# Hybrid decoder trunk on 8 cores: attention's loads on ScalarE's queue, output weights split during the output products, the first inversion in seven beats

## The chip, the cores and the metric

The kernel runs on all 8 cores of one Trainium2 chip. Every core runs the same program on its own part of the sequence; they share nothing during the run. The metric is the device time of the slowest core in microseconds (us). Engines are named as in the profile: PE is TensorE's matrix multiply, PEld its weight load, DVE is VectorE, ACT is ScalarE, POOL is GpSimd, SP is SyncE, which here only issues DMAs. DMAs are issued from two queues, that of SP and that of ACT, and all of them run on the core's 16 DMA engines.

## The reference, cut to what matters

One layer over x of shape (1, 2048, 1024), float32:

```python
h = rms_norm(x, norm_pre); proj = h @ w_in                      # 1024 -> 8712 columns
y_a = gdn_branch(...)         # gated DeltaNet: conv 4, chunked delta rule, 4 heads of 128
y_b = diff_attn_branch(...)   # two softmax maps per head, ALiBi, 4 heads of 128
y_c = short_conv_branch(...)  # B * conv3(C * x)
merged = sum(sigmoid(gate_b) * (y_b @ w_branch[b]) for b in 3 branches)   # 1024 wide
x = x + rms_norm(merged @ w_out, norm_post)
```

Two parts of it carry the change. The delta rule needs, for each chunk, the inverse of a unit lower triangular matrix. The last products are `branches @ w_branch` and `merged @ w_out`.

## The kernel before

Each core owns 256 rows of the output (two tiles of 128) and computes keys and values of the whole prefix for itself. A float32 product is made of three products: each operand is split into a high part (a copy by ACT) and a low part (the difference, by POOL or DVE), and `mm3` multiplies high by high, low by high and high by low (lines 975 to 977).

**Stage 1, projections (0 to 424 us).** 16 column units of `w_full` over the 2048 rows, in blocks of 512 rows. The last 8 units (attention's keys K, then its values V) are 32 blocks called beats. Beside each beat run pieces of the delta rule's preparation: Gram matrices (beats 2 to 17; PE's Gram matrix of a beat waits for `chunk_low` of DVE two chunks before it, which DVE does at the start of the same beat), and two inversions of 32x32 blocks on DVE. `INV_FROM, INV_BEATS = (13, 20), (6, 8)` says that inversion 0 runs over the 6 beats 13 to 18 and inversion 1 over the 8 beats 20 to 27; `inverse_groups` (line 166) shares the 31 rows out over the beats by a cost that grows with the square of the row. SP loads their input (`load_blocks`, line 676, four DMAs `inv_L<-low_all` at L683) and stores the results (`store_inverse`, L688 and L691, two DMAs `diag`). Both wait: `load_blocks(1)` for the lower triangles of all chunks and for the end of inversion 0, and inversion 1 starts by clearing `inv_Tt`, which waits for the stores of inversion 0 (`inverse_start`, line 1914). The last stores of inversion 1 are waited for by DVE's copy `xo_lo` (L1972) in beat 31, without which no own block starts.

**Stage 2, delta rule (424 to 660 us).** 16 chunks and a step after them. PE fills its waits with "own blocks": products of the core's own 256 rows with 56 column units `w_own`, 24 matmuls each. An own block o needs its weights loaded by SP (`load_own`, L629, issued when own block o-4 is done), copied by ACT (`own_high`), lowered by POOL (`own_low`, L856).

**Stage 3, attention (660 to 807 us).** 8 items: 4 heads times two row tiles. PE computes scores, ACT exponentials, PE transposes and weighs the values. Each head needs its keys `k_in` (1 MB twice, each into 64 partitions) and values `v_in` (1 MB); queries `q_in` come in two parts, head 0 (256 KB twice) and heads 1 to 3 (768 KB twice). SP issues all of these between its other work: after the chunk 15 loads head 0's queries, head 0's keys and then the queries of heads 1 to 3 (L646, L651, L646), after the delta rule's end (`delta_over`) head 0's values and head 1's keys (L655, L651). PE's scores of head 1 wait for head 1's keys and for the queries of heads 1 to 3.

**Stage 4, branch and output products (807 to 877 us).** 24 units (8 feature tiles d times 3 branches) of 12 matmuls. The weights of unit n go `load_wb` (SP, L796) to `wb_high` (ACT) to `wb_low` (POOL, L856), in 8 slots; each unit's result is gated by DVE, three of them are summed to `merged`, which ACT and DVE split (`merged_high`, `merged_low`). SP loads the first half of the output weights before attention ends (L812), ACT issues the second half from `wo_high` (L1717). ACT splits one output weight tile per d (`wo_high`), DVE one per d (`out_low`, L1756, 128x1024). The output products are 96 matmuls of 512 columns: row tile 0 for d 0 to 6, both halves, then d 7, then row tile 1. Then squares, root, scale and store.

PE runs its program in the order it is written; every wait stands in that order, and so it is for the other engines and both queues.

Of the kernel before, what the change touches and what calls it, by code (L numbers as in the profile page):

```python
# [31 lines left out]
KT = D // P  # L32
# [68 lines left out]
INV_FROM, INV_BEATS = (13, 20), (6, 8)  # L101
# [26 lines left out]
WO_EARLY = KT // 2  # L128
# [61 lines left out]
def build(nc, x_pieces, x_own, consts_in, vecs_in, w_full, w_ab_in, w_own, alibi_in, a_log, dt_bias, lam_vecs,  # L190
          norm_post, w_branch, w_out, out):
    with ExitStack() as ctx:
# [289 lines left out]
        M = {n: sem("m_" + n) for n in ("wo_hi", "wo_lo", "y_hi", "y_lo", "wb_hi", "wb_lo", "mm",  # L482
# [6 lines left out]
        wo_ld = [(s, 0) for s in sems("wo_ld", 2)] + [(s, 32 * H // 2) for s in k_ld]  # L489
        last_ld = sem("last_ld")  # L490
# [56 lines left out]
        def early_over(e):  # L547

            e.wait_ge(C["Tt"], TILES)
            e.wait_ge(C["k_dec"], TILES)  # L550
            e.wait_ge(C["v_beta"], TILES)
            e.wait_ge(Q["sums"], 2 * OWN_TILES)
            e.wait_ge(Q["decays"], OWN_TILES)
            e.wait_ge(Q["decayed"], 2 * OWN_TILES)
            for n in range(2):
                e.wait_ge(qa_st[n], 16 * H // 2)

# [16 lines left out]
        def _(sp):  # L574
# [67 lines left out]

            def load_queries(first, end, loaded):

                for half in range(2):
                    sp.dma_start(q_in[half * QK_DIM:(half + 1) * QK_DIM, first:end].rearrange("c h m t r -> c (h m) (t r)"),  # L646
                                 q_parts[first:end].rearrange("h (m c) t r -> c (h m) (t r)", m=MAPS)).then_inc(loaded, 16)

            def load_keys(h):
                for part in range(2):  # L650
                    sp.dma_start(k_in[h % 2][part * QK_DIM:(part + 1) * QK_DIM, :, :], k_parts[part, h].rearrange(  # L651
                        "(m c) r -> c m r", m=MAPS)).then_inc(k_ld[h % 2], 16)

            def load_values(h):
                sp.dma_start(v_in[:, :], v_saved[h]).then_inc(A["v_ld"], 16)  # L655
# [110 lines left out]
            for c in range(TILES + 1):  # L766
# [5 lines left out]
                if c == TILES - 1:  # L772
# [12 lines left out]

            def load_wb(n):
# [6 lines left out]
                elif n < WB_SLOTS:  # L793
# [3 lines left out]
                             ).then_inc(wb_ld[n % WB_SLOTS][0], 16)  # L797

# [7 lines left out]
            for j in range(-1, ITEMS + 1):  # L806
                if j == ITEMS - 1:
                    for n in range(FIRST_WBS):
                        load_wb(n)
                    sp.wait_ge(A["turn"], turns_to_probs(ITEMS - 2))  # L810
                    for d in range(WO_EARLY):
                        sp.dma_start(wo_raw[:, d, :], w_out[:, d, :]).then_inc(wo_ld[d][0], 16)  # L812
# [8 lines left out]
                h, t = j // OWN_TILES, j % OWN_TILES  # L821
                if t == 0 and 0 <= h < H - 1:

                    sp.wait_ge(A["turned"], turns_to_values(h))
                    load_values(h + 1)
                if t == 1 and 0 <= h < H - 2:
                    sp.wait_ge(A["score"], scores_before(j + 1))
                    load_keys(h + 2)
# [13 lines left out]

            sp.wait_ge(A["y"], H)
# [10 lines left out]
        def _(pool):  # L854
# [113 lines left out]
            for n in range(len(UNITS)):  # L968
                wb_low(n)

        @block.tensor
        def _(pe):
# [344 lines left out]
            for n, (d, b) in enumerate(UNITS):  # L1317
                w = n % WB_SLOTS
                pe.wait_ge(M["wb_lo"], n + 1)
# [14 lines left out]

            for nb in range(2):
                for d in range(KT - 1):
                    pe.wait_ge(M["lo"], d + 1)
                    pe.wait_ge(M["wo_lo"], d + 1)
                    out_part(0, nb, d)
            pe.wait_ge(M["lo"], KT)  # L1340
            pe.wait_ge(M["wo_lo"], KT)
            for nb in range(2):
                out_part(0, nb, KT - 1).then_inc(M["out_mm"], 1)
            pe.wait_ge(M["gated"], 3 * KT)
            for nb in range(2):
                for d in range(KT):
# [4 lines left out]
        def _(act):  # L1351
# [204 lines left out]
            for c in range(TILES + 1):  # L1556
# [113 lines left out]
            delta_over(act)  # L1670
            for o in att_owns(-1):
# [5 lines left out]
            for j in range(ITEMS + 1):  # L1677
# [24 lines left out]
                if t == 0 and 0 < h < H:  # L1702
                    take_values(h, late)
                if t == 0 and h:
# [7 lines left out]
            def wo_high(d):  # L1712
                loaded, before = wo_ld[d % WO_EARLY]
                act.wait_ge(loaded, before + 16 * (d // WO_EARLY + 1))
                f(wo_hi[:, d, :], wo_raw[:, d, :], ACT.Copy).then_inc(M["wo_hi"], 1)
                if d + WO_EARLY < KT:
                    act.dma_start(wo_raw[:, d + WO_EARLY, :], w_out[:, d + WO_EARLY, :]).then_inc(loaded, 16)  # L1717

# [10 lines left out]
            wo_high(0)  # L1729
            gate(1)  # L1730
            for d in range(2, KT):
# [22 lines left out]
        def _(dve):  # L1754
# [437 lines left out]
            for n, (d, b) in enumerate(UNITS):  # L2192
                g = gated[d % 2]
                if n == len(UNITS) - 1:
                    merged_low(KT - 2)
                    out_low(KT - 2)
# [6 lines left out]
                dve.wait_ge(M["gated"], n + 1)  # L2203
                if b == BRANCH_ORDER[1]:
# [85 lines left out]
```

## Time and profile before

| | us |
|---|---|
| time, median of 3 runs | 882.32 (880.84 to 885.07) |
| the profiled execution's own time | 883.97 |
| its span on the slowest core, core 7 | 882.1 |
| spans of the eight cores | 866.5 to 882.1 |
| PE busy | 824.2 (93%) |
| DVE busy | 500.9 (57%) |
| ACT busy | 354.0 (40%) |
| POOL busy | 384.0 (44%) |

The span runs from the first to the last instruction of a core. The own time is that of the same execution from outside; it is 1.9 us longer than the span of its slowest core. All rows below are of core 7 unless they say otherwise. The windows view gives for a stretch the time each engine was busy, the granted share of PE's clock (1.00 is 2.4 GHz, 0.50 is 1.2 GHz), and how busy the DMA engines were.

### The profile page before, as it was taken

The page shows a single profiled execution, that of the slowest core. Times are in us where ns is not written, and L with a number is a line of the kernel's source. Part 1 is how long each engine was busy: PE and PEld are TensorE (multiplying, and loading weights), DVE is VectorE, ACT ScalarE, POOL GpSimd, SP SyncE. Part 2 cuts the span into 40 slices and gives each one's busy share as a digit, 9 for nine tenths or more (in the row PEclk, how much of TensorE's full clock was granted, in tenths as well). Part 3 has the DMA queues.
Part 4 walks back from the last instruction along what each step waited for, and adds up shares of the span by engine and source line. Part 5 has one row for each costly group of instructions (what it writes and reads, how often), then busy time and mean ns, then how long its engine had stood idle before and what let it go on. Part 6 is the DMA issues. An engine that isn't in the chain of part 4 may idle for free.

```text
span 882.1 us, 13733 instructions; the slowest of 8 cores (866.5 to 882.1 us)
## 1 busy us (share of the span) xinstructions
PE 824.2 (93%) x5193; PEld 720.2 (82%) x5193; DVE 500.9 (57%) x936; ACT 354.0 (40%) x676; POOL 384.0 (44%) x226
## 2 busy tenths in 40 slices
PE   4999999999998979999999999999995899999887
PEld 2677888888887867878889999998994799989785
DVE  4883958566221289398723345546324756554792
ACT  5761213111565544201141434144324565656641
POOL 3781210220443433012367756666545666534740
PEclk9999999999999989999999999999997999999899
DMA  7421321124798976733796678666688676619931
GB/s 205 156 96 48 120 72 72 72 78 114 179 239 207 250 213 178 157 117 107 193 253 200 170 199 220 177 162 192 189 190 256 198 162 177 194 38 271 308 131 48
DMA packets 113905, 145.71 MB, mean 165 GB/s; under 512 B 32240, under 2 KB 80560, under 8 KB 110384
## 3 DMA queue, kind: packets, MB, share of 16 engines
q1 hardware_dynamic: 105120, 121.73, 50.6%
q10 hardware_dynamic: 8720, 23.11, 8.2%
q8 instruction: 42, 0.69, 0.4%
q14 instruction: 23, 0.19, 0.1%
HBM read 108.08 MB, written 36.73 MB: 164 GB/s over the span
## 4 chain that ended last, share of the span: by engine, by line
PE 67%; DMA 12%; DVE 10%; SPq 4%; issue 3%; ACT 2%; POOL 1%; DVEq 0%; ACTq 0%; POOLq 0%
PE bank L975 16%; PE bank L976 15%; PE bank L977 15%; PE bank L981 8%; DMA low_all<-dec 4%; DMA w_slot<-w_own 3%; PE bank L1222 2%; DVE inv_prod L1756 2%; PE bank L1257 2%; DMA Ts<-diag 2%; PE bank L1015 2%; PE bank L1243 2%; SPq L683 1%; DVE inv_Tt L1944 1%; DVE s_buf L1759 1%
## 5 line engine op out<-in xcount | busy, mean ns | idle before, releaser
L856 POOL TENSOR_TENSOR w_r<-w_slot,w_r 128x1024 fp32r<-128x1024 f32 x68 | 179.2, 2635 | 228.1 <-ACT w_r L1353 225.2
L975 PE MATMUL bank<-xT_hi,w_r 128*128 128x512 f32 x512 | 206.3, 403 | 14.0 <-DVE xT_lo L1759 11.2
L977 PE MATMUL bank<-xT_hi,w_r 128*128 128x512 f32 x512 | 201.7, 394 | 0.0
L976 PE MATMUL bank<-xT_lo,w_r 128*128 128x512 f32 x512 | 201.6, 394 | 0.0
L975 PE MATMUL bank<-xo_hi,w_r 128*128 128x256 f32 (+1 forms) x448 | 131.7, 294 | 12.3 <-POOL w_r L856 10.9
L1353 ACT ACTIVATE w_r<-w_slot 128x1024 fp32r<-128x1024 f32 (+1 forms) x74 | 74.7, 1029 | 168.7 <-DMA w_slot<-w_full 84.2
L975 PEld LDWEIGHTS bank<-xT_hi,w_r 128*128 128x128 f32 x512 | 97.8, 191 | 37.7 <-DVE xT_lo L1759 13.0
L976 PE MATMUL bank<-xo_lo,w_r 128*128 128x256 f32 (+1 forms) x448 | 126.6, 283 | 0.0
L977 PE MATMUL bank<-xo_hi,w_r 128*128 128x256 f32 (+1 forms) x448 | 126.3, 282 | 0.0
L977 PEld LDWEIGHTS bank<-xT_hi,w_r 128*128 128x128 f32 x512 | 97.4, 190 | 21.0
L976 PEld LDWEIGHTS bank<-xT_lo,w_r 128*128 128x128 f32 x512 | 97.7, 191 | 20.6 <-issue 1.0
L975 PEld LDWEIGHTS bank<-xo_hi,w_r 128*128 128x128 f32 x448 | 85.1, 190 | 15.0 <-POOL w_r L856 11.5
L976 PEld LDWEIGHTS bank<-xo_lo,w_r 128*128 128x128 f32 x448 | 85.2, 190 | 0.8 <-issue 0.5
L977 PEld LDWEIGHTS bank<-xo_hi,w_r 128*128 128x128 f32 x448 | 85.1, 190 | 0.0
L1759 DVE SCALAR_TENSOR_TENSOR stage<-raw,vec,stage 128x2048 f32<-128x2048 f32 x24 | 64.6, 2693 | 0.9
L856 POOL TENSOR_TENSOR raw<-raw,stage 128x512 fp32r<-128x512 f32 x16 | 17.8, 1114 | 83.9 <-ACT stage L1353 83.9
L2122 DVE CUSTOM_DVE_ANT_0 s_buf<-bank,alibi 128x512 f32<-128x512 f32 x64 | 40.0, 669 | 18.8 <-PE bank L1222 18.5
L856 POOL TENSOR_TENSOR pairM<-low,consts 128x512 f32<-128x512 f32 x16 | 20.5, 1284 | 69.0 <-DMA ktok<-ktok_all 69.0
L1756 DVE TENSOR_TENSOR state<-state_d,bank 128x512 f32<-128x512 f32 x15 | 10.3, 687 | 69.9 <-PE bank L981 69.9
L1756 DVE TENSOR_TENSOR inv_prod<-inv_Tt,inv_L 128x2 f32<-128x2 f32 (+45 forms) x122 | 45.1, 409 | 7.9 <-DMA inv_L<-low_all 7.8
L1756 DVE TENSOR_TENSOR raw<-bank,rs_pre 128x512 f32<-128x512 f32 x36 | 24.0, 686 | 42.6 <-PE bank L977 37.2
L856 POOL TENSOR_TENSOR wb_lo<-wb_raw,wb_hi 128x512 fp32r<-128x512 f32 x24 | 36.9, 1568 | 19.2 <-ACT wb_hi L1353 19.2
(214 smaller groups left out, 1498.2 us busy)
## 6 DMA issues: line engine op xcount, KB each, us to landing
w_slot<-w_own SPq DMA_DIRECT2D x56, 512.0 KB, 5.0
kv_saved<-stage ACTq DMA_DIRECT2D x8, 1024.0 KB, 3.9
k_in<-k_parts SPq DMA_DIRECT2D x8, 1024.0 KB, 12.1
w_slot<-w_full SPq DMA_DIRECT2D x14, 512.0 KB, 4.9
stage<-x_pieces SPq DMA_DIRECT2D x6, 1024.0 KB, 5.3
wb_raw<-w_branch SPq DMA_DIRECT2D x24, 256.0 KB, 6.0
kT<-kv_saved SPq DMA_DIRECT2D x16, 256.0 KB, 5.9
dec<-cum_rows SPq DMA_DIRECT2D x16, 256.0 KB, 6.1
```

The costliest lines, as they stand in the source:

```text
L856: return pool.tensor_tensor(out_, a, b, op)
L975: pe.matmul(dst, lhs[0], rhs[0], start=first, stop=False)
L976: pe.matmul(dst, lhs[0], rhs[1], start=False, stop=False)
L977: return pe.matmul(dst, lhs[1], rhs[0], start=False, stop=last)
L981: last = pe.matmul(dst[:, h * P:(h + 1) * P], lhs[:, h, :], rhs[:, h, :], start=True, stop=True)
L1015: last = pe.matmul(bank[AB_BANK + rb][0:4 * H, :], w_ab[:, k, :], x[:, k, rb * R:(rb + 1) * R], start=start, stop=stop)
L1222: last = pe.matmul(bank[n % SCORE_BANKS][:, 0:w], q_in[:, h, m, part, t * P:(t + 1) * P].bitcast(F32R), k_in[h % 2][:, m, g * R:g * R + w] ...
L1243: last = pe.transpose(dst[:, k * P:(k + 1) * P], s_buf[j % 2][:, 0, at:at + P], ident)
L1353: return act.activation(out_, in_, func, **kw)
L1756: return dve.tensor_tensor(out_, a, b, op)
L1759: return dve.scalar_tensor_tensor(out_, a, s, b, op0, op1)
L2122: dve.tensor_tensor_reduce(s_buf[p][:, m, g * R:g * R + w], bank[n % SCORE_BANKS][:, 0:w], alibi[:, t, g * R:g * R + w], 1.0, -3e38, ALU.a ...
```

## The change

- Inversion 0 runs over 7 beats (13 to 19) and inversion 1 over beats 21 to 28. The rows are shared out over 7 beats as 1-10, 11-17, 18-21, 22-24, 25-27, 28-29, 30-31; before, over 6, as 1-12, 13-18, 19-23, 24-26, 27-29, 30-31.
- `load_queries`, `load_keys`, `load_values` are issued by ACT instead of SP. Head 0's queries and keys are issued by ACT after its work on chunk 15, the values of head 0, the keys of head 1 and then the queries of heads 1 to 3 after `delta_over`; the later ones between the exponentials.
- Of the output weights two tiles are loaded before attention's end, the other six by SP after the last `load_wb`. ACT splits the first two at d = 6 and 7, the others at the end; DVE makes the low parts of the first two at d = 5 and 6, the other six after the last `merged_low`. Each tile has a semaphore of its own.
- The output products run d 0 to 3 for both row tiles first, then d 4 to 7 for row tile 0, then for row tile 1.
- DVE, not POOL, makes the low part of the branch weights of units 9, 12, 15, 18 and 21 (`DVE_WBS`).

```diff
-INV_FROM, INV_BEATS = (13, 20), (6, 8)
+INV_FROM, INV_BEATS = (13, 21), (7, 8)
-WO_EARLY = KT // 2
+WO_EARLY = 2
+WO_SPLIT = KT // 2
+DVE_WBS = [n for n in range(FIRST_WBS + 3, len(UNITS)) if n % 3 == 0]
@@ SP: taken out
-                    early_over(sp)
-                    all_stored(sp)
-                    load_queries(0, 1, A["q_ld"])
-                    load_keys(0)
-                    load_queries(1, H, A["q_rest_ld"])
-            delta_over(sp)
-            load_values(0)
-            load_keys(1)
@@ SP, output weights
+            def load_wo(d):
+                if d >= KT // 2:
+                    sp.wait_ge(A["turn"], turns_to_probs(ITEMS - 1))
+                sp.dma_start(wo_raw[:, d, :], w_out[:, d, :]).then_inc(wo_ld[d][0], 16)
...
+            for d in range(WO_EARLY, KT):
+                load_wo(d)
             sp.wait_ge(A["y"], H)
@@ PE, output products
+            pe.wait_ge(M["gated"], len(UNITS) - UNIT_BANKS + 2)
+            for d in range(WO_SPLIT):
+                pe.wait_ge(M["lo"], d + 1)
+                pe.wait_ge(M["wo_lo"], d + 1)
+                for t in range(OWN_TILES):
+                    for nb in range(2):
+                        out_part(t, nb, d)
+            for d in range(WO_SPLIT, KT):
+                pe.wait_ge(M["lo"], d + 1)
+                pe.wait_ge(M["wo_lo"], d + 1)
+                for nb in range(2):
+                    last = out_part(0, nb, d)
...
@@ ACT, loads of attention
+                if c == TILES - 1:
+                    early_over(act)
+                    all_stored(act)
+                    load_queries(act, 0, 1, A["q_ld"])
+                    load_keys(act, 0)
...
             delta_over(act)
+            load_values(act, 0)
+            load_keys(act, 1)
+            load_queries(act, 1, H, A["q_rest_ld"])
...
+                if t == 1 and h < H - 2:
+                    act.wait_ge(A["score"], scores_before(j + 1))
+                    load_keys(act, h + 2)
+                if j == 0:
+                    act.wait_ge(A["turned"], turns_to_values(0))
+                    load_values(act, 1)
@@ ACT, splits
-                wo_high(d - 1)
+                if d >= KT - WO_EARLY:
+                    wo_high(d - KT + WO_EARLY)
             for d in range(KT - 3, KT):
                 merged_high(d)
-                if d == KT - 2:
-                    wo_high(KT - 1)
+                wo_high(d - KT + 3 + WO_EARLY)
+            for d in range(WO_EARLY + 3, KT):
+                wo_high(d)
@@ DVE, in the loop over the units
+                if n + 3 in DVE_WBS:
+                    dve.wait_ge(M["wb_hi"], n + 4)
+                    k = (n + 3) % WB_SLOTS
+                    tt(wb_lo[k][:, :, :], wb_raw[k][:, :, :], wb_hi[k][:, :, :].bitcast(F32), ALU.subtract
+                       ).then_inc(M["wb_lo_dve"], 1)
...
-                    if 1 <= d < KT - 1:
-                        out_low(d - 1)
+                    if KT - 1 - WO_EARLY <= d < KT - 1:
+                        out_low(d - KT + 1 + WO_EARLY)
             merged_low(KT - 1)
-            out_low(KT - 1)
+            for d in range(WO_EARLY, KT):
+                out_low(d)
```

## Rows read from the trace of the kernel before

**Rows 1.** Spans and granted clock of the cores, the slowest and the fastest.

```profile
core 7: 882.1 us, clock 0.982
core 3: 866.5 us, clock 0.991
```

**Rows 2.** Waits of PE, 600 us to the end: total, times, longest.

```profile
PE bank L975 <- POOL w_r L856: 10.1, 1, 10.1
PE bank L975 <- POOL wb_lo L856: 4.3, 2, 3.2
...
PE bank L975 <- DVE m_lo L1756: 1.6, 1, 1.6
...
PE bank L975 <- DVE wo_lo L1756: 0.6, 1, 0.6
```

**Rows 3.** The same view of core 3, same stretch.

```profile
PE bank L975 <- POOL w_r L856: 9.4, 1, 9.4
PE bank L975 <- POOL wb_lo L856: 4.8, 6, 1.6
```

**Rows 4.** Chain of work that ended last, 640 to 680 us: start, us, what.

```profile
647.97 20.75 DMA w_slot<-w_own
```

**Rows 5.** Windows: stretch, length, PE, PEld, DVE, ACT, POOL busy, clock, DMA, GB/s.

```profile
650.00:660.00 10.00, 10.00 (x83) 9.52 (x82) 2.86 (x4) 2.59 (x4) 2.36 (x1) 1.00 1.00 206
660.00:670.00 10.00, 2.19 (x13) 1.59 (x12) 0.00 (x0) 1.26 (x2) 0.12 (x1) 0.79 1.05 293
```

**Rows 6.** Tile k_in, head 0's two loads, issued 643.8 and 644.4.

```profile
DMA to landing us min/median/max: 10.7/12.8/14.9
```

**Rows 7.** Tile q_in, heads 1 to 3, issued 645.1 and 646.4.

```profile
DMA to landing us min/median/max: 18.0/19.5/21.0
```

**Rows 8.** Tile w_slot, the four loads issued from 648.0 to 660.8.

```profile
DMA to landing us min/median/max: 12.6/15.8/20.8
```

**Rows 9.** Tile v_in, head 0's load, issued 672.8.

```profile
DMA to landing us min/median/max: 6.2/6.2/6.2
```

**Rows 10.** Timeline of PE: first scores of head 1.

```profile
694.92 0.94 PE L1222 MATMUL bank<-k_in,q_in 128*128 128x512 f32 x3
```

**Rows 11.** Waits of PE, 300 to 345 us.

```profile
PE bank L981 <- DVE dec L1756: 6.0, 3, 3.1
```

**Rows 12.** Timeline of DVE: start, us, what, idle before it and its releaser.

```profile
316.65 0.35 DVE L1756 TENSOR_TENSOR inv_prod<-inv_Tt,inv_L 128x66 f32<-128x66 f32 x2
...
375.13 0.16 DVE L1756 TENSOR_TENSOR inv_prod<-inv_Tt,inv_L 128x1 f32<-128x1 f32 x1 [5.33 <-DMA inv_L<-low_all]
...
420.14 2.08 DVE L1972 CAST xo_lo<-xT_lo 128x2080 fp32r<-128x2080 f32 x1 [1.23 <-DMA diag<-inv_prod]
```

**Rows 13.** Timeline of SP's queue, beats 19 and 20.

```profile
362.64 7.27 SPq L683 DMA_DIRECT2D inv_L<-low_all  x4
369.95 0.83 SPq L577 DMA_DIRECT2D w_slot<-w_full  x1
```

**Rows 14.** Timeline of PE: first branch product, first and last output product.

```profile
807.82 0.47 PE L975 MATMUL bank<-y_hi,wb_hi 128*128 128x256 f32 x1
...
849.92 0.40 PE L975 MATMUL bank<-wo_hi,m_hi 128*128 128x512 f32 x1
...
876.18 0.40 PE L977 MATMUL bank<-wo_hi,m_lo 128*128 128x512 f32 x1
```

**Rows 15.** Timeline of ACT: the gate's load of d = 2.

```profile
818.72 0.84 ACT L1353 ACTIVATE gate_in<-gate_in 128x768 f32<-128x768 f32 x1 [4.28 <-DMA gate_in<-gates]
```

**Rows 16.** Timeline of POOL in the branch products.

```profile
826.16 22.18 POOL L856 TENSOR_TENSOR wb_lo<-wb_raw,wb_hi 128x512 fp32r<-128x512 f32 x14 [0.28 <-ACT wb_hi L1353]
```

**Rows 17.** Timeline of DVE: the splits of the output weights of three tiles.

```profile
835.44 2.31 DVE L1756 TENSOR_TENSOR wo_lo<-wo_raw,wo_hi 128x1024 fp32r<-128x1024 f32 x1
...
841.99 2.31 DVE L1756 TENSOR_TENSOR wo_lo<-wo_raw,wo_hi 128x1024 fp32r<-128x1024 f32 x1
...
855.36 1.22 DVE L1756 TENSOR_TENSOR wo_lo<-wo_raw,wo_hi 128x1024 fp32r<-128x1024 f32 x1
```

More of the change, by code:

```diff
@@ L480, in build @@
         k_ld = sems("k_ld", 2)
-        M = {n: sem("m_" + n) for n in ("wo_hi", "wo_lo", "y_hi", "y_lo", "wb_hi", "wb_lo", "mm",
+        M = {n: sem("m_" + n) for n in ("wo_hi", "wo_lo", "y_hi", "y_lo", "wb_hi", "wb_lo", "wb_lo_dve", "mm",
                                         "gated", "gate", "sum", "hi", "lo", "out_mm", "sq", "ss", "ln", "root", "normed",
@@ L489, in build @@
         wo_ld = [(s, 0) for s in sems("wo_ld", 2)] + [(s, 32 * H // 2) for s in k_ld]
+        wo_ld += [(s, 32 * TILES // 2) for s in rows_ld] + [(s, 16 * TILES // 2) for s in kTc_ld]
         last_ld = sem("last_ld")
@@ L556, in early_over, with load_queries, load_keys, load_values @@
                 e.wait_ge(qa_st[n], 16 * H // 2)
+        def load_queries(e, first, end, loaded):
+            for half in range(2):
+                e.dma_start(q_in[half * QK_DIM:(half + 1) * QK_DIM, first:end].rearrange("c h m t r -> c (h m) (t r)"),
+                             q_parts[first:end].rearrange("h (m c) t r -> c (h m) (t r)", m=MAPS)).then_inc(loaded, 16)
+        def load_keys(e, h):
+            for part in range(2):
+                e.dma_start(k_in[h % 2][part * QK_DIM:(part + 1) * QK_DIM, :, :], k_parts[part, h].rearrange(
+                    "(m c) r -> c m r", m=MAPS)).then_inc(k_ld[h % 2], 16)
+        def load_values(e, h):
+            e.dma_start(v_in[:, :], v_saved[h]).then_inc(A["v_ld"], 16)
         def delta_over(e):
@@ L641, in store_own @@
                     sp.dma_start(gates[n // 3, n % 3], gate_st[n % GATE_STS][:, :]).then_inc(gate_out[n % GATE_STS][0], 16)
[L643 to L655, printed above, removed]
             def load_gram(c):
@@ L820, in _ @@
                     load_own(o + 4)
[L821 to L828, printed above, removed]
             store_own(N_OWN - 1)
@@ L841, in _ @@
                     load_gates(d)
+            for d in range(WO_EARLY, KT):
+                load_wo(d)
             sp.wait_ge(A["y"], H)
@@ L968, in _ @@
             for n in range(len(UNITS)):
-                wb_low(n)
+                if n not in DVE_WBS:
+                    wb_low(n)
         @block.tensor
@@ L1318, in _ @@
                 w = n % WB_SLOTS
-                pe.wait_ge(M["wb_lo"], n + 1)
+                if n in DVE_WBS:
+                    pe.wait_ge(M["wb_lo_dve"], DVE_WBS.index(n) + 1)
+                else:
+                    pe.wait_ge(M["wb_lo"], n + 1 - len([m for m in DVE_WBS if m < n]))
                 if d == 0:
@@ L1333, in out_part @@
                            (wo_hi[:, d, cols], wo_lo[:, d, cols]), d == 0, d == KT - 1)
-            for nb in range(2):
[L1336 to L1346, printed above, removed]
+            pe.wait_ge(M["gated"], len(UNITS) - UNIT_BANKS + 2)
[10 more added lines that the diff above has]
+                    last = out_part(0, nb, d)
+                    if d == KT - 1:
+                        last.then_inc(M["out_mm"], 1)
+            for nb in range(2):
+                for d in range(WO_SPLIT, KT):
                     last = out_part(1, nb, d)
@@ L1703, in _ @@
                     take_values(h, late)
+                    if h < H - 1:
+                        act.wait_ge(A["turned"], turns_to_values(h))
+                        load_values(act, h + 1)
                 if t == 0 and h:
@@ L1712, in wo_high @@
             def wo_high(d):
-                loaded, before = wo_ld[d % WO_EARLY]
-                act.wait_ge(loaded, before + 16 * (d // WO_EARLY + 1))
+                loaded, before = wo_ld[d]
+                act.wait_ge(loaded, before + 16)
                 f(wo_hi[:, d, :], wo_raw[:, d, :], ACT.Copy).then_inc(M["wo_hi"], 1)
-                if d + WO_EARLY < KT:
-                    act.dma_start(wo_raw[:, d + WO_EARLY, :], w_out[:, d + WO_EARLY, :]).then_inc(loaded, 16)
             def merged_high(d):
@@ L1728, in _ @@
             y_high(BRANCH_ORDER[2])
-            wo_high(0)
             gate(1)
```

3 lines of the change are left out of this document (removed).

## The prediction

> **What bounds the kernel now.** I read the cores first: core 7 is the slowest and core 3 the fastest, 15.6 us apart [rows 1]. PE is busy 93% of the span, so the time is PE's work plus the places where it stands. PE's waits name them. After 600 us there are one of 10.1 us at the entry of attention and 4.3, 1.6 and 0.6 us in the last products [rows 2]; between 300 and 345 us there are three, 6.0 us in all [rows 11]. Core 3 has the same first two [rows 3], so they belong to the program. The chain says what the 10.1 us are: a load of own weights issued at 648.0 that took 20.75 us [rows 4], in a queue behind head 0's keys and the queries of heads 1 to 3. The windows say how full the DMA engines are there: 1.00 and 1.05 from 650 to 670, while PE is busy 2.2 of the second 10 us [rows 5].
>
> **The queue move.** What is taken away: the load of own weights for block 39 no longer waits behind 4 MB. Costs per transfer, from landings less the gap of issue: the two halves of head 0's keys landed at 654.5 and 659.3, 4.8 us apart [rows 6]; the queries of heads 1 to 3 at 663.1 and 667.5, so 3.8 and 4.4 us [rows 7]; the four own weights at 668.7 to 673.5 with their gate stores between them, so (673.5 - 668.7)/3 = 1.6 us each with its store [rows 8]; head 0's values 6.2 us with latency [rows 9]. In the new order block 39's weights share the engines with the keys. They take between 4 us (alone) and 10 us (turn by turn with the keys); I take 10, landing at 658, with PE ready for them at about 662.2. Head 0's keys land later by the own weights let in ahead of them, 659.3 + 2 x 1.6 = 662.5 at worst, 660.7 at best; PE wants them at 660.6. I take a wait of 0.7 us. So the 10.1 us go, and the following own block, which ran at the low clock for 1.7 us too long, with them.
>
> What is late next: head 1. Its scores need head 1's keys and the queries of heads 1 to 3, which are now last in ACT's queue. Before, PE came there at 694.9 without a wait [rows 10]. Now it comes at 694.9 - 10.1 - 1.7 + 0.7 = 683.8. The transfers: ACT issues the values 4.1 us after block 39's weights land (as 668.7 to 672.8 before [rows 8, 9]), so at 658.5 + 4.1 = 662.6. Then 6.2 for the values, 4.8 + 5.3 for the keys (the second half's spacing bounded by 4.4 and 5.3), 8.2 for the queries, and three more own weights with stores that PE's earlier blocks ask for, 3 x 1.6 = 4.8: 691.9, with 0.6 for ACT's issue of the queries behind the keys 692.5. PE waits 8.7 us. The wait is as long as the old one, after which the clock was low for some 4 us at half speed, 2.1 us. Gain: 694.9 - 692.5 - 2.1 = 0.3 us. Bounds: if transfers on two queues overlapped fully PE would not wait, gain 11; if each own weight delays the others by 3 us instead of 1.6, loss 4.
>
> ACT's own side: five DMA issues in chunk 15 and nine later. SP needed 0.6 us for a load of keys; 2.5 us in chunk 15 stand before ACT's next work at 645.1, and SP issued the same four by 645.0. The loads before the first exponentials cost 3.5 us, and ACT has more than 4 us idle there. Cover gone, each costs its 0.6. SP is freed of the waits for `early_over` and `delta_over`, which hid behind a full queue anyway.
>
> The Trainium skill ("DMA: Bandwidth & Descriptors", Issuing engines are not separate DMA queues) says that DMAs of all issuing engines run on the same 16 DMA engines and interleave, and that issuing from more engines only saves sequencer time. By it the gain here is about nothing; without it, it would be the 11 us of the bound. The windows at 1.00 point its way.
>
> **Inversion.** DVE's rows 11 and 12 leave beat 13: from 316.65 to 317.7, 1.1 us [rows 12]. Later beats get shorter too (4.2 us of rows against 7.3, 4.1 against 5.1), so PE, whose Gram matrix waits for DVE at each beat's start, is done with beat 17 some 2.6 us earlier; of the 6.0 us of waits [rows 11] some 3 stay, since the input of inversion 0 and POOL's interference do not change. But the stage ends where two strands meet: PE's last block (423.5) and inversion 1, whose last store lets `xo_lo` run 420.14 to 422.2 [rows 12]. That leaves 1.3 us. Inversion 1 starts with its input at 375.1. In the new order `load_blocks(1)` goes once inversion 0 ends, about 360.0 instead of 362.6 [rows 13], but the stores of inversion 0 are now issued behind the four input loads (7.3 us), the next weights and two own weights, at about 369.7 instead of 359.8. They need 7.4 us as before: 377.1, plus the clearing of 1.0: inversion 1 begins at 378.1, 3.0 us later. It then escapes 2.0 us of interference by POOL's split of those weights (2.4 us, which fell into its seventh row). So `xo_lo` ends at 422.2 + 1.0 = 423.2 against 423.5: gain 0.3 us, rounded with PE's side to 0.4. Bounds: stores at 374.5 give 2.6 (PE's side binds), stores at 382 and a clock drop give -6.
>
> **Branch products.** From 807.8 to 849.9 [rows 14], 42.1 us for 24 units. A unit of 12 matmuls takes 1.45 us where PE does not wait: 34.8. The rest is the 4.3 us of waits [rows 2] and 3.4 us of low clock after the longer of them. Those waits come from DMA: the gate's load for d = 2 ended ACT's idle of 4.3 us at 818.7 [rows 15], with the weights of units 7 and 8 behind it. Ahead of it stood output weights: two tiles of SP's and one of ACT's, 512 KB each, at 1.3 us a tile. Without them it lands 2.5 to 4 us earlier, and PE's need for unit 7 is at 818.2: wait 0 to 1.4. Later POOL no longer sets the pace: it took 22.18 us for 14 splits, 1.58 each [rows 16], against PE's 1.45; of three splits per d it keeps two. I take 34.8 + 0.7 = 35.5.
>
> **DVE.** Its cycle per d was 841.99 - 835.44 = 6.55 us [rows 17], longer than PE's 4.35; a split of 1.22 us alone took 2.31 beside POOL [rows 17]. New: 0.69 for a branch split in place of 1.22, and two POOL splits beside it instead of three: 3.2 + 2 x 0.95 = 5.1 us. Over six d and with the two output splits at d = 5 and 6 (2.4) it falls 7.4 us behind PE, which is about the 7.2 us that six banks allow: no wait for banks. But the third output split comes after all of that: gate, sum, ACT's copy, low part and split, 43.3 us after 807.8, when PE, done with units at 35.5 and with d 0 and 1 (8 parts of 0.69 us, 5.5) wants it at 41.0. PE waits 2.3 us. The other five splits, 1.2 each, keep ahead of PE's 2.8 per d. Six weights land before: last `load_wb` at about 832, 7.6 us for six tiles.
>
> **Output products.** 96 matmuls in 876.6 - 849.9 = 26.7 us [rows 14] with 2.2 of waits and 1.7 of low clock; clean 22.2. New 22.2 + 2.3 + 1.5 (part chance of a low clock) = 26.0. So from 807.8 to the end 61.5 against 68.8: 7.3 us. A core like 3, whose six waits for POOL are short [rows 3], gets 3.
>
> **Sum.** 0.3 + 0.4 + 7.3 = 8.0 from the profiled execution's own 883.97: 876.0. That execution is 1.7 us above the median of 882.3; since the slowest core of another run need not be one with core 7's long waits, I leave that difference to the range.
>
> **The rivals.** (a) The queues really help: block 39 is early and head 1's data come by 685, since own weights fill what 64-partition loads leave. For it: 4 MB and 293 GB/s in the stretch where own weights moved, 206 with keys alone [rows 5]. Against it: the share is 1.00 in both. It gives 8 us more: 868. (b) Gains are given back: the stores of inversion 0 land at 382, own blocks start 4 to 5 us late with a low clock, and head 1 waits 1 to 2 us longer. For it: three transfers now stand ahead of the stores. It gives 876 + 5 = 881. (c) Slower: DVE becomes the bound of the branch products. Place: the gating, which frees PE's banks. If its cycle does not fall, because each of its splits now meets a POOL split, at 7 us per d PE waits 6 x (7 - 4.35) + 2.9 - 7.2 = 11.6 us for banks, and the last part takes 34.8 + 11.6 + 25.2 = 71.6, 2.8 more than now; it decides from 6.5 us per d on. Other gains off by 1: 886, and up to 890 with low clocks. For it: 6.55 before. Against it: less work on both engines.
>
> **How the numbers follow.** The forecast has 0.43 (872 to 880), (a) 0.20, (b) 0.24, (c) 0.13. Range 866 to 886: from (a) with a little more to (c)'s beginning. About 0.5%, 4.4 us, is what a measurement can tell: faster is below 877.9, slower above 886.7. Faster: 0.20 + 0.33 of the forecast's 0.43 + 0.03 of (b): 0.56. Slower: most of (c) with some of (b), 0.11. Same 0.33. The likeliest case alone: 872 to 880.
>
> **What would show it.** PE's 10.1 us wait for `w_r` gone and a wait of 6 to 10 us before the first scores of head 1, with DMA share near 1.00 between. Waits for `dec` about 3 us; `xo_lo` ending after PE's last block. No wait for `wb_lo` over 1.5 us; DVE's cycle near 5.1; a wait for `wo_lo` of the third tile. Wrong: no wait at head 1, or a wait for `gated` in the units.

## The result, and the profile after

The changed kernel takes 896.64 us (median of 6 runs) against 881.58 us, 1.016 of before, with a 95% interval of 1.0121 to 1.0199. Two of the six executions, 968.91 and 974.51 us, fell in a slower state of the chip, in which the cores of one die show a lower granted clock; the ratio uses the other four, 893.77 to 896.92 us. By these the kernel is slower by some 14 us, outside the forecast range of 866 to 886. Its profiled execution took 894.11 us; of it:

| | before | after |
|---|---|---|
| span of the slowest core | 882.1 (core 7) | 892.3 (core 5) |
| spans of the eight cores | 866.5 to 882.1 | 882.2 to 892.3 |
| PE, DVE, ACT, POOL busy | 824.2, 500.9, 354.0, 384.0 | 825.9, 510.9, 355.3, 368.1 |

PE is busy only 1.7 us longer, so most of the time went into standing. Cores of one execution differ by more than the effects sought (15.6 us before [rows 1]), so I cut each core's span at six instructions, the bounds of five stages, and took the mean over the eight cores. Stage A runs from the first row of inversion 0 to the first own block, B to attention's first scores, C to the first branch product, D is the branch products, E the output products. In us, with the ratio of the timed runs to those of the kernel before in the same series:

| kernel | A | B | C | D | E | ratio |
|---|---|---|---|---|---|---|
| before | 110.0 | 234.4 | 147.6 | 41.9 | 23.5 | 1 |
| after | 114.1 | 235.6 | 160.9 | 39.8 | 21.9 | 1.0160 |
| e1_loads_on_sp | 114.0 | 236.4 | 147.9 | 40.0 | 21.9 | 1.0028 |
| e2_inv_six | 109.9 | 234.6 | 160.9 | 40.2 | 21.9 | 1.0088 |
| e3_wo_alone | 109.9 | 235.0 | 147.6 | 40.4 | 21.9 | 0.9953 |
| e4_late_keys_sp | 114.3 | 236.0 | 149.2 | 39.4 | 21.9 | 1.0031 |
| e5_keys_after_own | 115.8 | 236.6 | 151.9 | 39.7 | 21.9 | 1.0066 |
| e6_stores_first | 110.1 | 234.1 | 147.7 | 39.8 | 21.8 | 0.9975 |
| e7_head1_first_act | 110.0 | 235.7 | 144.8 | 39.3 | 21.9 | 0.9893 |
| e8_head1_first_sp | 109.6 | 235.1 | 146.9 | 40.0 | 21.9 | 0.9946 |
| e9_queries_item0 | 109.7 | 236.8 | 141.0 | 39.7 | 21.8 | 0.9868 |
| e10_late_keys_act | 110.0 | 236.0 | 161.7 | 40.1 | 21.9 | 1.0106 |
| e11_wo_pool_lows | 110.6 | 234.7 | 148.2 | 37.4 | 22.2 | 0.9919 |
| e12_both | 109.8 | 235.0 | 140.8 | 36.8 | 22.2 | 0.9832 |

After less before: +4.1, +1.2, +13.3, -2.1, -1.6, together +14.9. The part ahead of stage A was 1.8 us shorter in this execution, so the mean span of the eight cores rose by 13.0. The loss is attention's, then the join ahead of the own blocks.

**Attention.** Waits of PE on core 5 after, 650 to 826 us (total, times, longest):

```profile
PE bank L1235 <- ACT probsT L1352: 8.7, 2, 4.5
PE bank L1214 <- issue: 6.3, 1, 6.3
PE bank L1235 <- DVE s_buf L1774: 3.6, 2, 2.5
PE bank L1214 <- DVE att_small L2137: 1.9, 2, 1.5
...
PE bank L967 <- POOL w_r L847: 1.1, 1, 1.1
```

The 10.1 us of [rows 2] are 1.1 now (last line). In their place stand 6.3 us before head 1's first scores at 696.9 (the profile puts them down to "issue"; the queries issued at 668.5 landed 28.3 us later, at 696.8), and two waits for `probsT` (the probabilities, transposed, that ACT copies for PE), which before had none. They end at 728.3 and 766.9, at the start of items 2 and 4. All eight cores have them: 8.3 to 9.3 us in two waits. The clock was low at the first of them too: in the windows view the third number from the end is the granted clock, 0.50 and 0.60 here.

```profile
728.00:731.00 3.00, 2.72 (x13) 2.75 (x14) 0.00 (x0) 2.18 (x5) 1.97 (x2) 0.50 0.00 0
731.00:735.00 4.00, 4.00 (x24) 4.00 (x23) 0.33 (x2) 2.80 (x5) 1.97 (x1) 0.60 0.02 4
```

Why `probsT` is late stands in the timeline of ACT and its queue (ACTq), core 5 (start, length, what, in brackets the idle time before it):

```profile
710.03 0.59 ACTq L570 DMA_DIRECT2D k_in<-k_parts  x1
...
710.65 0.61 ACTq L570 DMA_DIRECT2D k_in<-k_parts  x1
...
724.62 1.06 ACT L1352 ACTIVATE w_r<-w_slot 128x1024 fp32r<-128x1024 f32 x1 [10.65 <-DMA w_slot<-w_own]
725.58 1.99 ACT L1352 ACTIVATE s_buf<-s_buf,att_small 128x2048 f32<-128x2048 f32 x1
...
727.57 1.06 ACT L1352 ACTIVATE probsT<-bank 128x512 f32<-128x512 f32 x2
```

ACT stands 10.65 us at the copy of own weights, and the exponentials and `probsT` that PE waits for are queued behind it. SP issued these weights at 712.83, and they took 11.8 us:

```profile
DMA to landing us min/median/max: 11.8/11.8/11.8
```

The keys had been issued at 710.03 and 710.65 and took 7.7 and 13.4 us: weights of 512 KB landed at 724.6, keys of 2 MB at 724.0. The packets in the trace say how: from 712.83 on no packet of these weights starts until 719.07, 1.4 us after the first half of the keys has landed (717.7); then packets of both queues run side by side, and the weights end after the keys. Before, on the same core, the own weights went into the one queue at 709.91, just ahead of the keys, and landed after 5.4 us:

```profile
709.91 0.33 SPq L629 DMA_DIRECT2D w_slot<-w_own  x1
710.28 1.22 SPq L651 DMA_DIRECT2D k_in<-k_parts  x2
```

```profile
DMA to landing us min/median/max: 5.4/5.4/5.4
```

The order in the queue protects just this load. The next own weights, issued at 714.12 behind the keys, took 12.6 us before too, but ACT wanted them later, and PE has no wait for `probsT` there.

**The join.** PE on core 5 after waits 5.9 us for `xo_lo` (360 to 450 us); in that view of before, `xo_lo` is not among the waits. All eight cores have this wait after (3.7 to 6.8 us) and none before. The clock is low from there too (0.50 in 424 to 427).

```profile
PE bank L967 <- DVE xo_lo L1987: 5.9, 1, 5.9
```

SP's queue after, to hold against [rows 13], and the first operation of inversion 1:

```profile
361.26 3.86 SPq L687 DMA_DIRECT2D inv_L<-low_all  x4
365.17 2.60 SPq L595 DMA_DIRECT2D w_slot<-w_full  x1
367.81 0.90 SPq L647 DMA_DIRECT2D w_slot<-w_own  x2
368.76 0.64 SPq L692 DMA_DIRECT2D diag<-inv_Tt  x1
369.44 0.69 SPq L695 DMA_DIRECT2D diag<-inv_prod  x1
```

```profile
378.63 0.91 DVE L1937 MEMSET inv_Tt<- 128x1024 f32 x1 [11.76 <-DMA diag<-inv_prod]
```

DVE stood 11.76 us for the stores. Before, on this core, they were issued at 361.57 and 362.49, and DVE cleared `inv_Tt` at 370.44.

**Last products.** Waits of PE on core 5 after, 824 to 890 us, and DVE's busy groups there (x count, busy us, mean ns, idle time before):

```profile
PE bank L967 <- DVE wb_lo L1771: 3.0, 4, 1.7
PE bank L967 <- POOL wb_lo L847: 1.3, 1, 1.3
```

```profile
L1771 DVE TENSOR_TENSOR wb_lo<-wb_raw,wb_hi 128x512 fp32r<-128x512 f32 x5 | 4.7, 942 | 1.3 <-ACT wb_hi L1352 1.2
```

No wait for `wo_lo` or `m_lo` is left, against 0.6 and 1.6 in [rows 2]; but four waits for low parts that DVE now makes.

### The profile page after: what moved, and what is told of

It is laid out like the page before. It is cut to its first block, busy times and chain, and to the rows that moved or that the text cites. A ratio compares the mean times of both kernels' runs of the same rounds, so it can differ in the third digit from the quotient of the medians.

```text
span 892.3 us, 13728 instructions; the slowest of 8 cores (882.2 to 892.3 us)
## 1 busy us (share of the span) xinstructions
PE 825.9 (93%) x5193; PEld 722.2 (81%) x5193; DVE 510.9 (57%) x941; ACT 355.3 (40%) x676; POOL 368.1 (41%) x221
## 4 chain that ended last, share of the span: by engine, by line
PE 66%; DMA 13%; DVE 12%; issue 4%; ACT 2%; SPq 2%; DVEq 0%; ACTq 0%
PE bank L967 15%; PE bank L969 15%; PE bank L968 15%; PE bank L973 9%; DMA w_slot<-w_own 4%; DMA low_all<-dec 4%; DVE inv_prod L1771 3%; PE bank L1214 2%; DMA diag<-inv_prod 2%; DVE inv_Tt L1959 2%; DVE xT_lo L1774 2%; PE bank L1249 2%; PE bank L1235 2%; DMA stage<-x_pieces 1%; PE bank L1007 1%
## 5 line engine op out<-in xcount | busy, mean ns | idle before, releaser
L847 POOL TENSOR_TENSOR w_r<-w_slot,w_r 128x1024 fp32r<-128x1024 f32 x68 | 172.2, 2532 | 254.3 <-ACT w_r L1352 251.9
L967 PE MATMUL bank<-xo_hi,w_r 128*128 128x256 f32 (+1 forms) x448 | 133.8, 299 | 7.6 <-DVE xo_lo L1987 5.9
L968 PE MATMUL bank<-xo_lo,w_r 128*128 128x256 f32 (+1 forms) x448 | 128.5, 287 | 0.0
L969 PE MATMUL bank<-xo_hi,w_r 128*128 128x256 f32 (+1 forms) x448 | 128.0, 286 | 0.0
L967 PEld LDWEIGHTS bank<-xT_hi,w_r 128*128 128x128 f32 x512 | 97.0, 190 | 36.2 <-DVE xT_lo L1774 15.6
L967 PEld LDWEIGHTS bank<-xo_hi,w_r 128*128 128x128 f32 x448 | 87.3, 195 | 10.4 <-DVE xo_lo L1987 6.3
L968 PEld LDWEIGHTS bank<-xo_lo,w_r 128*128 128x128 f32 x448 | 87.3, 195 | 0.9 <-issue 0.5
L969 PEld LDWEIGHTS bank<-xo_hi,w_r 128*128 128x128 f32 x448 | 87.1, 194 | 0.0
L1774 DVE SCALAR_TENSOR_TENSOR stage<-raw,vec,stage 128x2048 f32<-128x2048 f32 x24 | 66.6, 2777 | 0.9
L2137 DVE CUSTOM_DVE_ANT_0 s_buf<-bank,alibi 128x512 f32<-128x512 f32 x64 | 40.4, 670 | 26.6 <-PE bank L1214 26.2
L1774 DVE SCALAR_TENSOR_TENSOR xT_lo<-stage,vec,xT_hi 128x512 fp32r<-128x512 f32 x32 | 45.1, 1463 | 5.0 <-ACT xT_hi L1352 5.0
L1214 PE MATMUL bank<-k_in,q_in 128*128 128x512 f32 (+1 forms) x128 | 37.2, 415 | 8.2 <-issue 6.3
## 6 DMA issues: line engine op xcount, KB each, us to landing
k_in<-k_parts ACTq DMA_DIRECT2D x8, 1024.0 KB, 13.3
```

The lines of the kernel that those rows point to most:

```text
L847: return pool.tensor_tensor(out_, a, b, op)
L967: pe.matmul(dst, lhs[0], rhs[0], start=first, stop=False)
L968: pe.matmul(dst, lhs[0], rhs[1], start=False, stop=False)
L969: return pe.matmul(dst, lhs[1], rhs[0], start=False, stop=last)
L1214: last = pe.matmul(bank[n % SCORE_BANKS][:, 0:w], q_in[:, h, m, part, t * P:(t + 1) * P].bitcast(F32R), k_in[h % 2][:, m, g * R:g * R + w] ...
L1774: return dve.scalar_tensor_tensor(out_, a, s, b, op0, op1)
```

## The experiments

Theory from these rows: the queue move costs some 12 us by where it puts the keys of heads 2 and 3; the inversion costs some 6 at the join; the output-weight part gains some 4. The first three kernels leave out one or two of the three parts. Attention's loads back on SP, at their old places:

```diff
-                load_queries(act, 0, 1, A["q_ld"])   # and all other loads of attention
+                load_queries(sp, 0, 1, A["q_ld"])
```

> The changed kernel with attention's queries, keys and values issued by SP again, at the places and in the order of the kernel before; inversion in seven beats and the output weights as changed. Theory (the queue move is the loss: 11 to 14 us between the first scores and the first branch product, among them two waits at heads 2 and 3 of 4.5 us each with a low clock): the wait of about 10 us for own block 39 comes back, the waits at heads 1, 2 and 3 go, and first scores to first branch product takes 147 to 150 us again. Time 880 to 884, 0.997 to 1.003 of before. Rival (the loss is made at the join of stage 1, whose later start and low clock only show later): 891 to 895, and the attention stretch stays near 160.

Measured 1.0028 (1.0006 to 1.0051). Stage C is 147.9 us, 13 less than after. Of PE's waits the long one is back (core 0):

```profile
PE bank L984 <- POOL w_r L864: 10.6, 1, 10.6
```

Stage A keeps its 114.0. So the attention loss is the queue move's, and the rival, that it starts at the join, falls.

```diff
-INV_FROM, INV_BEATS = (13, 21), (7, 8)
+INV_FROM, INV_BEATS = (13, 20), (6, 8)
```

> The changed kernel with the inversions over the old beats, (13, 20) and (6, 8); everything else as changed. Theory: the join at the start of the own blocks gets its 2 to 6 us back (xo_lo ends before PE's last block, no low clock there), attention stays slow: 892 to 894, 1.011 to 1.015 of before. Rival (the inversion is the main loss): 882 to 885. Rival (the seven beats cost nothing, the join waits for something else): 896 to 897.

Measured 1.0088 (1.0063 to 1.0113), a larger gain than the 1.011 to 1.015 that I expected: stage A falls to 109.9 and C stays at 160.9. The inversion costs 0.7%, half of what the queue move costs.

Both edits together leave the output-weight part alone:

> The kernel before with the output-weight part of the change alone (weights loaded late and split during the output products, order of the output products, five low parts by DVE); attention's loads on SP and the old inversion beats. Theory: first branch product to last output product takes 61 to 62.5 us on every core instead of 63.8 to 68.8, all else as before: 876 to 879, 0.993 to 0.998 of before. Rival (the slowest core of before was slow for another reason and the gain isn't seen): 881 to 882.

Measured 0.9953 (0.9927 to 0.9979). The four kernels form a square. The queue move costs 1.3% (1.0160 to 1.0028) with the seven beats and 1.35% (1.0088 to 0.9953) without; the seven beats cost 0.7% (1.0160 to 1.0088) with the queue move and 0.75% without. The parts add up.

**What in the queue move.** Only four of ACT's sixteen DMAs of attention go back to SP (the prediction and the expectation below count fourteen; the trace has eight of keys, four of queries and four of values), the keys of heads 2 and 3, behind the item's own weights:

```diff
-                if t == 1 and h < H - 2:          # ACT
-                    act.wait_ge(A["score"], scores_before(j + 1))
-                    load_keys(act, h + 2)
+                if t == 1 and 0 <= h < H - 2:     # SP, after load_own(o + 4)
+                    sp.wait_ge(A["score"], scores_before(j + 1))
+                    load_keys(sp, h + 2)
```

> The changed kernel with only the keys of heads 2 and 3 (four of ACT's fourteen DMAs of attention) issued by SP, behind the own weights that are asked for in the same item. Theory (on ACT's queue these keys share the DMA engines with own weights asked for a microsecond later, which then land with the end of the keys; ACT stands at own_high, and PE waits for probabilities behind it): PE's waits of about 4 us at items 2 and 4 go with their low clocks, 6 to 11 us in all; time 886 to 890, 1.005 to 1.010 of before; the wait at head 1 stays. Rival (what costs is ACT's time to issue DMAs, 0.6 us each, and this is the same for the ten left): gain of 2 us, 894.

Measured 1.0031 (1.0009 to 1.0053), better than expected. C is 149.2, so these four loads carry 11.7 of the 13.3 us. On core 1, PE's waits from 660 to 814 us have no `probsT` (nor has any other core's), and the wait of head 1 is whole:

```profile
PE bank L1218 <- issue: 8.2, 1, 8.2
PE bank L1239 <- DVE s_buf L1775: 2.8, 2, 1.6
PE bank L971 <- POOL w_r L851: 2.0, 1, 2.0
```

The edit takes from ACT both the time to issue and a queue of its own. The next kernel parts them: ACT issues as many DMAs, but those keys one item later, behind the copy of that item's own weights.

```diff
                 for o in att_owns(j):
                     own_high(o + 2)
+                if t == 0 and 0 < h < H - 1:
+                    act.wait_ge(A["score"], scores_before(j))
+                    load_keys(act, h + 1)
```

> The changed kernel with the keys of heads 2 and 3 still issued by ACT, but one item later, after own_high has taken the own weights of that item. ACT issues as many DMAs as in the changed kernel. Theory (the loss is that own weights, asked for by SP while 2 MB of keys are on ACT's queue, share the DMA engines with them and land with their end): the waits at items 2 and 4 go as they did with these keys on SP's queue; 884 to 887, 1.003 to 1.006 of before. Rival (ACT's own time for four issues, which stand between its exponentials and its copies): the waits stay, 894 to 897.

Measured 1.0066 (1.0038 to 1.0094), a little above the forecast of the theory: the `probsT` waits go on all cores, C is 151.9. What ACT waits for own weights from 700 to 800 us tells the two theories apart. After (core 5), then this kernel (core 1), then, for comparison, e4_late_keys_sp (core 1):

```profile
ACT w_r L1352 <- DMA w_slot<-w_own: 20.9, 2, 10.7
```

```profile
ACT w_r L1352 <- DMA w_slot<-w_own: 3.8, 1, 3.8
```

```profile
ACT w_r L1356 <- DMA w_slot<-w_own: 8.4, 2, 4.3
```

Before had 8.8 in 2 waits and PE did not notice; 10.7 at a time is too much. The load that took 11.8 us on core 5 after takes 4.0 here on the same core (issued at 715.1), with no keys in flight:

```profile
DMA to landing us min/median/max: 4.0/4.0/4.0
```

What this kernel keeps above e4_late_keys_sp is in part a wait for the later keys, 2.5 us on core 1:

```profile
PE bank L1214 <- DMA k_in<-k_parts: 2.5, 2, 2.0
```

The rest of its ratio is in stages A (115.8) and B, which the edit does not touch. So it is the order on the DMA engines, not ACT's issue time. The edit done alone, on e3_wo_alone:

> As e3_wo_alone (0.9953), but the keys of heads 2 and 3, and nothing else, are issued by ACT at the place of the changed kernel, ahead in time of the own weights of their item. Theory: this edit alone carries the loss of the queue move: two waits of about 4 us at items 2 and 4 with low clocks, first scores to first branch product 158 to 160 us instead of 147.6, 1.007 to 1.010 of before. Rival (the waits arise only together with the early loads on ACT's queue): 0.995 to 0.998.

Measured 1.0106 (1.0046 to 1.0165), C 161.7, both just above the forecast. Both waits are there (core 6, 664 to 827 us), beside the old wait for own block 39:

```profile
PE bank L981 <- POOL w_r L861: 9.5, 1, 9.5
PE bank L1249 <- ACT probsT L1366: 8.6, 2, 4.5
```

These four DMAs alone cost 14 us of stage C (161.7 against 147.6). The rival is out.

**What in the inversion.** On e1_loads_on_sp, the stores of inversion 0 are issued first:

```diff
                 if c - 2 == TILES - 1:
+                    store_inverse(0)
                     load_blocks(1)
-                if n == INV_FROM[0] + INV_BEATS[0]:
-                    store_inverse(0)
```

> The changed kernel with attention's loads on SP (as in e1_loads_on_sp, 1.0028) and the two stores of inversion 0 issued ahead of the four input loads of inversion 1 and of the loads of w_full and own weights behind them. Inversion in seven beats stays. Theory (inversion 1 starts late because the stores that its clearing waits for stand behind those loads): inversion 1 starts 3 to 6 us earlier, PE's wait at the first own block goes from 4.5 to 6 us to 0 to 2, no low clock there: 877 to 880, 0.995 to 0.999 of before. Rival (inversion 1 starts with its beat, 21 instead of 20, whatever the stores do): start and wait stay, 883 to 884.

Measured 0.9975 (0.9948 to 1.0003). From the first row of inversion 0, inversion 1 starts after 61.2 us, where it was 60.1 before and 68.0 after; stage A is 110.1, and the wait for `xo_lo` is gone. The stores' place was the cost in stage A. The seven beats then bring nothing: the last block ends 110.3 us after inversion 0's first row, 110.2 before. In the changed kernel it was 108.8; here `w_full`'s next weights stand behind stores and loads, and seven of the cores have a wait of 0.9 to 2.4 us near 380 (core 0):

```profile
PE bank L983 <- POOL w_r L863: 2.4, 1, 2.4
```

**What in the output weights.** On e3_wo_alone, POOL makes all low parts of the branch weights:

```diff
-DVE_WBS = [n for n in range(FIRST_WBS + 3, len(UNITS)) if n % 3 == 0]
+DVE_WBS = []
```

> As e3_wo_alone (0.9953), but POOL makes the low parts of all branch weights again, those of units 9, 12, 15, 18 and 21 too. Theory (most of what the output-weight part brings is that output weights no longer stand ahead of the gates and branch weights in the queue, and one split per d taken off each of ACT and DVE): y_hi to the last output product goes from 62.3 to 63 us, 0.996 to 0.997. Rival (POOL's splits, 1.58 us each beside DVE's, set the pace of the units): 64 to 66 us, 0.998 to 1.000.

Measured 0.9919 (0.9886 to 0.9952); the intervals of the two ratios overlap, but D is 37.4 us on average (36.3 to 38.3 over the cores) against 40.4 (39.1 to 41.6). Both expectations missed: handing splits to DVE costs 3 us in D and gains 0.3 in E. PE's waits for low parts in the last products on core 0, in e3_wo_alone (first two lines) and in this kernel:

```profile
PE bank L984 <- DVE wb_lo L1771: 2.2, 2, 1.4
PE bank L984 <- POOL wb_lo L864: 2.1, 2, 1.5
```

```profile
PE bank L984 <- POOL wb_lo L864: 1.7, 2, 1.4
```

POOL in the last products of e3_wo_alone and of this kernel (core 0):

```profile
L864 POOL TENSOR_TENSOR wb_lo<-wb_raw,wb_hi 128x512 fp32r<-128x512 f32 x17 | 25.2, 1505 | 12.0 <-ACT wb_hi L1369 12.0
```

```profile
L864 POOL TENSOR_TENSOR wb_lo<-wb_raw,wb_hi 128x512 fp32r<-128x512 f32 x21 | 32.1, 1561 | 6.3 <-ACT wb_hi L1369 6.3
```

With all 21 of them POOL still waits 6.3 us for ACT, so it was not the bound. DVE in e3_wo_alone, on the other hand, stands in order at a low part whose input isn't there, with gates behind it:

```profile
820.64 1.30 DVE L1771 TENSOR_TENSOR wb_lo<-wb_raw,wb_hi 128x512 fp32r<-128x512 f32 x1 [1.42 <-ACT wb_hi L1369]
822.03 0.43 DVE L1771 TENSOR_TENSOR gated<-bank,gate_in 128x256 f32<-128x256 f32 x1
```

**A faster kernel.** The wait at head 1 is for 1.5 MB of queries, of which head 1 needs a third.

```diff
-            load_queries(act, 1, H, A["q_rest_ld"])
+            load_queries(act, 1, 2, A["q_rest_ld"])
+                    if h == 0:                       # SP, item 1, ahead of head 2's keys
+                        load_queries(sp, 2, H, A["q_ld"])
```

> Changed kernel with three edits: keys of heads 2 and 3 on SP (as e4_late_keys_sp), old inversion beats (as e2_inv_six), and behind head 1's keys only head 1's queries (256 KB twice) are loaded on ACT's queue, those of heads 2 and 3 (512 KB twice) on SP's queue one item later. Theory, adding the parts measured: 1.0031 - 0.0075 = 0.9956 without the last edit; the last takes 5.5 of the 7 to 8 us of wait before head 1's first scores, since its data land 5.5 us earlier: 0.989, 872. Rival (the wait at head 1 is for its keys and the order within the queue matters little): 0.995, 878.

Measured 0.9893 (0.9864 to 0.9923). Head 1's first scores (684.7 on core 3) wait for no load any more; on this core alone PE waits 3.3 us earlier on, for head 0's values. What is late next is head 2: its keys, behind those queries, hold up its first scores on core 3 by 3.4 us:

```profile
726.10 1.80 PE L1222 MATMUL bank<-k_in,q_in 128*128 128x512 f32 x6 [3.44 <-DMA k_in<-k_parts]
```

The same split with everything on SP's queue:

> The output-weight part alone (as e3_wo_alone, 0.9953), everything of attention on SP's queue, and the queries of heads 1 to 3 (768 KB twice) no longer loaded between head 0's keys and own block 39's weights: those of head 1 are issued behind head 1's keys, those of heads 2 and 3 in item 1. Theory (the 10 us wait for own block 39 is for the bytes ahead of it in one queue): the wait falls by 5.5 to 8 us, head 1's data land before PE wants them: 870 to 873, 0.986 to 0.990 of before. Rival (the wait moves to head 1 as it did in the changed kernel): 877 to 879, 0.995.

Measured 0.9946 (0.9916 to 0.9977), the rival's number, though not by the rival's wait. The 10 us wait went to 3.0 on core 3, yet C lost only 0.7 us of 147.6: in its place stand a wait for `probsT` that ends at 689.8, after head 1's first scores, and one for head 2's keys that ends at 726.3.

```profile
PE bank L986 <- POOL w_r L866: 3.0, 1, 3.0
PE bank L1256 <- ACT probsT L1373: 3.0, 1, 3.0
PE bank L1235 <- DMA k_in<-k_parts: 2.6, 1, 2.6
```

In item 1 the queries of heads 2 and 3 and the keys of head 2, 3 MB, go into the queue one behind the other. In e8_head1_first_sp the DMA share on core 0 was 1.05 and 1.00 from 710 to 730, but only 0.20 and 0.30 from 690 to 710; in e7_head1_first_act it was 0.51 and 0.51 there. So, on e7_head1_first_act, those queries go one item earlier:

> As e7_head1_first_act (0.9893), but the queries of heads 2 and 3 are issued by SP one item earlier, in item 0, where the DMA share of that kernel is about 0.5, and not ahead of head 2's keys. Theory: the wait of 2 to 4 us at item 2 (718 to 727) with its low clock is own weights behind 3 MB in SP's queue; it goes for 2 to 5 us: 0.984 to 0.988 of before. Rival (the wait is the order of PE, DVE and ACT at the start of an item, which a slack of PE elsewhere used to hide): 0.989 to 0.990.

Measured 0.9868 (0.9826 to 0.9909). C is 141.0, 3.8 us less, and the wait for head 2's keys, 0.7 to 4.0 us on the eight cores before this edit, is gone but for 0.3 us on core 0; it had been for the keys themselves, not for own weights as my expectation said. With POOL's low parts:

> As e9_queries_item0 (0.9868), with the low parts of all branch weights made by POOL as in e11_wo_pool_lows (0.9919 where e3_wo_alone had 0.9953). Theory (the two act in different stages and add up): y_hi to the last output product 59.5 us instead of 61.6, 0.983 to 0.985 of before. Rival (with attention shorter, POOL is still behind when the units begin, and the gain of e11 is lost): 0.986 to 0.988.

Measured 0.9832 (0.9784 to 0.9880), 872.06 us in the median: the fastest of the study, though its interval overlaps that of e9_queries_item0. C 140.8 and D 36.8 show both gains. Its spans run from 857.9 to 867.7.

## Why the prediction was wrong, step by step

- **What bounds the kernel, and that 10.1 us go:** right; 0.8 to 2.0 us are left over the eight cores.
- **Head 1 is late next, and PE waits 8.7 us:** right; 6.3 us on core 5, 4.2 to 7.8 over the cores. Up to there the queue move was worth about nothing, as forecast: with only these loads on ACT (e4_late_keys_sp), C is 149.2 against 147.9. The rule of the Trainium skill that I cited ("DMA: Bandwidth & Descriptors", Issuing engines are not separate DMA queues), that the engines are the same and the DMAs interleave, agrees with the trace from 719 to 722 us on core 5 after, where packets of both queues start in each microsecond; from 712.8 to 719 only those of ACT's queue did.
- **The step that failed, "ACT's own side: five DMA issues in chunk 15 and nine later":** the trace has four in chunk 15 and twelve later, and for the later ones I counted 0.6 us of issue each and no change of order. The sum had no term for the keys of heads 2 and 3. The runs put 11.7 of the 14.9 us there: on core 5, 8.7 us are two waits for `probsT`, and the clock is low behind the first of them (0.50 and 0.60). Elsewhere I let an own weight and its neighbour delay each other by 1.6 us; issued 2.8 us behind the first of 2 MB of keys it took 11.8 us, against 5.4 ahead of them. The other queue brought no bandwidth, as I argued, but it took away the order by which this short load landed ahead of a long one, and for that I had no term.
- **Inversion, +0.4 us:** wrong in sign, the join moved by 4.1 us and stage B grew by 1.2. PE's side came about half as said: the waits for `dec` fell (5.5 to 3.9 us on core 5, 6.0 to 2.8 on core 7), those for `kT` grew beside them (1.9 to 3.5, and none to 2.3), and the last block ended 1.4 us earlier. The mis-sized term is the start of inversion 1: +3.0 forecast, +7.9 us on average, counted from inversion 0's first row. I had named the stores behind the loads, but sized them on core 7, where inversion 1 began 62.7 us after inversion 0; the mean was 60.1. Also, the stores took longer to land, 7.8 and 8.9 us after issue on core 5. The result is rival (b) in kind and near its price of 5 us, but not by its terms: the stores landed at 378.3 on core 5, not 382, and the wait at head 1 did not grow.
- **Branch and output products, 61.5 us:** 62.3 on core 5, 61.7 on average, but the terms missed: units 40.4 on core 5 for 35.5, output products 21.9 for 26.0. The wait for `wo_lo` of the third tile never came. The units' 4.3 us of waits are mostly the new low parts of DVE; its cycle (near 5.1: `m_lo` at 839.56, 845.07, 849.81) was forecast, but I looked only for its lag behind PE's banks, not for its place in the chain from `wb_hi` to the next unit. The working has two slips: the clean 22.2 of the output products should be 26.7 - 2.2 - 1.7 = 22.8 by its own terms (21.9 came), and 34.8 + 4.3 + 3.4 is 42.5, not the 42.1 of the units. And the 7.3 us of gain were core 7's. Its 68.5 us were the longest of eight; the mean before was 65.4, the mean gain 3.7.
- **Rivals:** (a) did not occur; (c) did not: no wait for `gated`. That the loads on ACT's queue stop ACT itself was no rival of mine, and it carried most of the result.

What stays open: the seven beats cost 5.3 us by the stages and about 6.4 by the timed ratios (0.72% of 882), and the 1.2 us of stage B in it are not shown to be theirs, since B lies between 234.1 and 236.8 in the kernels that start the own blocks on time. What e8_head1_first_sp gives back of its first wait is explained only as far as the waits shown. Which part of the output-weight change brings its gain, the later loads or the new order of the products, was not separated. Nor is it shown why no packet of the own weights starts for 6.2 us while both halves of the keys are under way.

## What to carry to other kernels

When a load moves to another queue, list every short load that used to be issued ahead of it in the same queue, and who stands in order at that short load: the order made the short load land first here, in 5.4 us, and with the keys on another queue it landed last, in 11.8. A DMA issued by a computing engine is not only its 0.6 us; ask which loads it will now run beside, and what the engine waits for next. And size a term on the mean of the cores, not on the slowest one, whose long waits are partly its own.

## What the runs showed of the hardware

- 512 KB issued 2.8 us after 1 MB plus 1 MB of keys, on another queue, landed 0.6 us after the last of them (724.6 against 724.0); the same 512 KB 0.4 us ahead of them in one queue took 5.4 us, and with no keys in flight (e5_keys_after_own) 4.0 us. Its first packet started 6.2 us after its issue, against 0.9 us in the kernel before (core 5).
- DVE's split of 128x512 took 0.69 us with POOL idle and 1.30 us beside a split of POOL's, in the same stage of core 5 after (848.29 and 836.41).
- Stage times averaged over the cores repeat far better than spans, which differ by 10 us and more between the cores of one execution. A was 114.0, 114.1 and 114.3 us in three kernels with the seven beats, 109.6 to 110.6 in the ten others with six beats or the stores first; only e5_keys_after_own, 115.8, stands out.
